# Key products of the first two input tiles moved in among the value products, in an encoder layer on eight cores

## The diff under test

For input tiles 0 and 1 the key products of the first pair of heads are made in the value stage, each in three column pieces (256, 80 and 336), from two weight slices of 64 KB loaded for themselves and split by ScalarE and VectorE; the key stage leaves these two tiles out. Banks 6 and 7 thus hold key sums from the start, and the sums of squares go to bank 5, 6 and 7 in three pieces, with three square roots instead of two, which are awaited before the sample values go to bank 5. The first piece of the input is issued ahead of the first half of the first weight tile. The products of ones before the first input are 7 instead of 9.

```diff
--- before.py
+++ after.py
@@ -76,7 +76,9 @@
 FIRST_TILES, FIRST_KS = 2, 2
 FIRST_X = C_KEYS + FIRST_TILES * P
 
-WARM_UP = 9
+WARM_UP = 7
+
+SQUARE_SUMS = ((5, P, 0, 384), (6, HALF_KEYS, 384, 154), (7, HALF_KEYS, 538, 154))
 
 PIECES = ((0, 1), (1, 2), (2, 4), (4, 6), (6, 8))
 
@@ -191,7 +193,11 @@
     bias = [late(f"bias{s}", [KEYS]) for s in range(2)]
     prob = [late(f"prob{s}", [KEYS]) for s in range(2)]
     xg_own = at("xg_own", [KT, U_COLS], ("late", o))
-    v_raw = [at(f"v_raw{i}", [KT * P], ("late", o + 4 * KT * U_COLS + i * SLOT)) for i in range(W_K0 - W_V)]
+    o_raw = o + 4 * KT * U_COLS
+    v_raw = [at(f"v_raw{i}", [KT * P], ("late", o_raw + i * SLOT)) for i in range(W_K0 - W_V)]
+    o_first = o_raw + (W_K0 - W_V) * SLOT
+    k_raw = [at(f"k_raw{k}", [P], ("late", o_first + 4 * P * k)) for k in range(FIRST_KS)]
+    k_part = [[at(f"k_part{k}{i}", [P], ("late", o_first + 4 * P * (FIRST_KS + 2 * k + i)), F32R) for i in range(2)] for k in range(FIRST_KS)]
     pt = late("pt", [KEY_TILES, 2, P])
     kt = at("kt", [PAIRS, ALL_KEYS], ("keys", 0))
     x_sqr = [at(f"x_sqr{s}", [XC], ("q", s * XCB)) for s in range(2)]
@@ -286,6 +292,7 @@
         back_mm, sample_put = sem("back_mm"), sem("sample_put")
         map_mm, pool_put = sem("map_mm"), sem("pool_put")
         post_sq, post_y, post_sum = sem("post_sq"), sem("post_y"), sem("post_sum")
+        first_k_in, first_k_high, first_k_low = [sem(f"first_k_in{k}") for k in range(FIRST_KS)], sem("first_k_high"), sem("first_k_low")
         ones_made, ss_high, ss_low, both_roots = sem("ones_made"), sem("ss_high"), sem("ss_low"), sem("both_roots")
         norm_mm, norm_root, norm_inv = sem("norm_mm"), sem("norm_root"), sem("norm_inv")
         gains_made, x_gained, rooted, n_sq, n_sum = sem("gains_made"), sem("x_gained"), sem("rooted"), sem("n_sq"), sem("n_sum")
@@ -390,10 +397,11 @@
                 sp.dma_start(k_new[j, :, OWN_P:OWN_P + DEC], kt[:, j, KEYS:ALL_KEYS]).then_inc(k_out, 16)
 
 
+            load_first_x(0)
             sp.dma_start(v_raw[0][:, 0:D_ATTN], w_stream[W_V, :, 0:D_ATTN]).then_inc(first_half_in, 16)
-            load_first_x(0)
             load_rest_of_x(0)
             load_first_x(1)
+            sp.dma_start(k_raw[1][:, :], w_stream[W_K0, :, P:2 * P]).then_inc(first_k_in[1], 16)
             sp.dma_start(v_raw[0][:, D_ATTN:2 * D_ATTN], w_stream[W_V, :, D_ATTN:2 * D_ATTN]).then_inc(raw_in[0], 16)
             load_rest_of_x(1)
             for i in range(1, 4):
@@ -462,9 +470,9 @@
         @block.tensor
         def _(pe):
             def mm3(out, hi, lo, a_hi, a_lo, first, last):
-                pe.matmul(out, hi, a_hi, start=first, stop=False)
-                pe.matmul(out, hi, a_lo, start=False, stop=False)
-                return pe.matmul(out, lo, a_hi, start=False, stop=last)
+                pe.matmul(out, hi, a_hi, start=first, stop=False, skip_group_check=True)
+                pe.matmul(out, hi, a_lo, start=False, stop=False, skip_group_check=True)
+                return pe.matmul(out, lo, a_hi, start=False, stop=last, skip_group_check=True)
 
             def by_k(t):
                 return t[:, :].rearrange("p (k n) -> p k n", k=KT)
@@ -487,6 +495,13 @@
                 return mm
 
 
+            def first_keys(k, piece, w_part_of, x_part_of, first):
+
+                bank, to, lo, hi = ((6, 0, C_KEYS, FIRST_X), (6, FIRST_X - C_KEYS, FIRST_X, C_KEYS + HALF_KEYS),
+                                    (7, 0, C_KEYS + HALF_KEYS, XC))[piece]
+                pe.matmul(ps[:, bank, to:to + hi - lo], k_part[k][w_part_of][:, :], xs[:, k, x_part_of, lo:hi], start=first, stop=False,
+                          skip_group_check=True)
+
             pe.wait_ge(const_made, 1)
             for _ in range(WARM_UP):
                 pe.matmul(ps[:, 7, 0:P], ones[:, :], ones[:, :], start=True, stop=True)
@@ -496,34 +511,47 @@
 
                     pe.wait_ge(ones_made, 1)
                     pe.wait_ge(ss_low, 1)
-                    for i in range(2):
+                    for bank, to, lo, n in SQUARE_SUMS:
                         for part in range(2):
-                            mm = pe.matmul(ps[:, 6 + i, 0:XC // 2], ones_part[:, :], ss_part[part][:, i * XC // 2:(i + 1) * XC // 2],
-                                           start=(part == 0), stop=(part == 1))
+                            mm = pe.matmul(ps[:, bank, to:to + n], ones_part[:, :], ss_part[part][:, lo:lo + n],
+                                           start=(bank == 5 and part == 0), stop=(part == 1), skip_group_check=True)
                     mm.then_inc(in_mm, 1)
                 s = slot_of(W_V + k // 2)
                 half = slice(D_ATTN * (k % 2), D_ATTN * (k % 2 + 1))
                 first, last = k == 0, k == KT - 1
                 w_hi, w_lo = w_part[s + 1][:, half], w_part[s][:, half]
 
-                pe.wait_ge(wv_high if k else wv_first_high, max(k, 1))
                 t0 = 0
                 if k < FIRST_KS:
+                    pe.wait_ge(first_k_high, k + 1)
+                    pe.wait_ge(x_first, k + 1)
+                    first_keys(k, 0, 0, 0, first)
+                    pe.wait_ge(first_k_low, k + 1)
+                    first_keys(k, 0, 1, 0, False)
+                pe.wait_ge(wv_high if k else wv_first_high, max(k, 1))
+                if k < FIRST_KS:
                     t0 = FIRST_TILES
-                    pe.wait_ge(x_first, k + 1)
                     for t in range(t0):
                         pe.matmul(ps[:, t, :], xs[:, k, 0, token_tile(t)], w_hi, start=first, stop=False)
                     pe.wait_ge(x_first_low, k + 1)
+                    first_keys(k, 0, 0, 1, False)
                     for t in range(t0):
                         pe.matmul(ps[:, t, :], xs[:, k, 1, token_tile(t)], w_hi, start=False, stop=False)
                     pe.wait_ge(wv_low, k + 1)
                     for t in range(t0):
                         pe.matmul(ps[:, t, :], xs[:, k, 0, token_tile(t)], w_lo, start=False, stop=False)
                 pe.wait_ge(x_high, k + 1)
+                if k < FIRST_KS:
+                    for piece in (1, 2):
+                        first_keys(k, piece, 0, 0, first and piece == 2)
+                        first_keys(k, piece, 1, 0, False)
                 for t in range(t0, KEY_TILES):
                     pe.matmul(ps[:, t, :], xs[:, k, 0, token_tile(t)], w_hi, start=first, stop=False)
 
                 pe.wait_ge(x_low, k + 1)
+                if k < FIRST_KS:
+                    for piece in (1, 2):
+                        first_keys(k, piece, 0, 1, False)
                 for t in range(t0, KEY_TILES):
                     pe.matmul(ps[:, t, :], xs[:, k, 1, token_tile(t)], w_hi, start=False, stop=False)
                 pe.wait_ge(wv_low, k + 1)
@@ -532,6 +560,7 @@
                     if last:
                         mm.then_inc(v_mm, 1)
                 if last:
+                    pe.wait_ge(in_root, len(SQUARE_SUMS))
                     mm = sample_values(range(KT))
                 if k % 2:
                     mm.then_inc(w_used, 1)
@@ -543,14 +572,12 @@
                 hi, lo = by_k(w_part[s + 1]), by_k(w_part[s])
                 if quarter == 0:
                     pe.wait_ge(wk_low, j + 1)
-                if half == 0:
-                    if j == 0:
-                        pe.wait_ge(in_root, 2)
-                    else:
-                        pe.wait_ge(k_t, 2 * (j - 1) + c + 1)
+                if half == 0 and j:
+                    pe.wait_ge(k_t, 2 * (j - 1) + c + 1)
                 col = slice(C_KEYS + c * HALF_KEYS, C_KEYS + (c + 1) * HALF_KEYS)
                 for k in range(4 * half, 4 * half + 4):
-                    mm = mm3(ps[:, 6 + c, 0:HALF_KEYS], hi[:, k, :], lo[:, k, :], xs[:, k, 0, col], xs[:, k, 1, col], k == 0, k == KT - 1)
+                    if j or k >= FIRST_KS:
+                        mm = mm3(ps[:, 6 + c, 0:HALF_KEYS], hi[:, k, :], lo[:, k, :], xs[:, k, 0, col], xs[:, k, 1, col], j > 0 and k == 0, k == KT - 1)
                 if half:
                     mm.then_inc(w_used if c else k_mm, 1)
 
@@ -866,6 +893,7 @@
                 act.activation(warmed[:, :], eps[:, :], func).then_inc(warm, 1)
 
             act.dma_start(vec[:, :, :], vecs).then_inc(vec_in, 16)
+            act.dma_start(k_raw[0][:, :], w_stream[W_K0, :, 0:P]).then_inc(first_k_in[0], 16)
             act.wait_ge(const_made, 5)
             load_table(ACT.Sqrt)
 
@@ -882,6 +910,8 @@
                 lo = 0
                 if k < FIRST_KS:
                     lo = FIRST_X
+                    act.wait_ge(first_k_in[k], 16)
+                    copy(k_part[k][0][:, :], k_raw[k][:, :]).then_inc(first_k_high, 1)
                     act.wait_ge(first_x_in[k], 16)
                     times(xs[:, k, 0, 0:lo], x_raw[:, k, 0:lo], vec[:, G_PRE, k:k + 1]).then_inc(x_first, 1)
                 if k == 1:
@@ -903,8 +933,8 @@
             split_keys(0)
 
             act.wait_ge(in_mm, 1)
```

(9 more changed lines are left out.)

## What the kernel has to compute

```python
def trunk_layer(x, p, mixer, ...):
    h = rmsnorm(x, g_mix_pre)
    qkvu = jnp.einsum("btd,de->bte", h, w_in)      # 1024 -> 4 * 512
    q = qkvu[..., :D_ATTN].reshape(B, T, N_HEADS, HEAD_DIM)
    k = qkvu[..., D_ATTN:2 * D_ATTN].reshape(B, T, N_HEADS, HEAD_DIM)
    v = qkvu[..., 2 * D_ATTN:3 * D_ATTN].reshape(B, T, N_HEADS, HEAD_DIM)
    u = qkvu[..., 3 * D_ATTN:]
    attn, pool, state = mixer(q, k, v, u)
    mix = jnp.einsum("bte,ed->btd", jnp.concatenate([attn, pool], axis=-1), w_out)
    x = x + rmsnorm(mix, g_mix_post)
    hf = jnp.einsum("btd,df->btf", rmsnorm(x, g_ff_pre), w_ff1)
    ff = jnp.einsum("btf,fd->btd", jnp.square(jax.nn.relu(hf)), w_ff2)
    x = x + rmsnorm(ff, g_ff_post)
    gate = jax.nn.sigmoid(jnp.einsum("btd,de->bte", x, w_ple_gate))
    ple = gate * jnp.einsum("btp,pd->btd", p, w_ple)
    x = x + rmsnorm(ple, g_ple_post)
```

## Baseline

| | before |
|---|---|
| median of 3 executions | 262.99 us (262.72 to 264.3) |
| profiled execution, its time | 263.12 us |
| its span on the slowest core | 261.1 us (259.6 to 261.1 over the cores) |
| TensorE products busy | 254.7 us, 98% |
| TensorE weight loads busy | 241.1 us, 92% |
| VectorE, ScalarE, GpSimd busy | 87.2, 66.8, 25.6 us |
| granted TensorE clock of the cores | 0.996 to 1.000 |
| DMA rate in the first two fortieths of the span | 135 and 260 GB/s |

### One profiled run, no edit

The page is one execution under the profiler, slowest core; times in us unless marked ns, Lnnn a source line. Parts: engine busy times, 40 slices in busy tenths (PEclk is TensorE's granted clock), DMA queues, the critical chain, the costliest instruction groups (busy, mean ns, idle before and its releaser), DMA issues.

```text
span 261.1 us, 4856 instructions; the slowest of 8 cores (259.6 to 261.1 us)
## 1 busy us (share of the span) xinstructions
PE 254.7 (98%) x2087; PEld 241.1 (92%) x2087; DVE 87.2 (33%) x195; ACT 66.8 (26%) x130; POOL 25.6 (10%) x43
## 2 busy tenths in 40 slices
PE   7999999999999999999999999999999999999993
PEld 6678889999989988999999999999999999999992
DVE  2589781025642526029143000000000000026554
ACT  3698370013432353412112000000000000014142
POOL 3154000003800000200700000000000000000000
PEclk9999999999999999999999999999999999999999
DMA  6999999887554949999999999999999995000002
GB/s 135 260 319 297 288 268 315 252 219 227 119 132 156 242 82 315 311 343 331 325 348 316 307 321 317 349 330 330 325 311 321 347 330 204 3 0 0 3 0 83
DMA packets 21956, 61.87 MB, mean 237 GB/s; under 512 B 4112, under 2 KB 6672, under 8 KB 21680
## 3 DMA queue, kind: packets, MB, share of 16 engines
q1 hardware_dynamic: 21648, 61.41, 75.7%
q10 hardware_dynamic: 288, 0.16, 0.2%
HBM read 60.30 MB, written 1.26 MB: 236 GB/s over the span
## 4 chain that ended last, share of the span: by engine, by line
PE 94%; DMA 2%; DVE 2%; issue 0%; SPq 0%; ACT 0%; DVEq 0%
PE ps L679 33%; PE ps L817 22%; PE ps L561 6%; PE ps L465 4%; PE ps L467 4%; PE ps L466 4%; PE ps L524 3%; PE ps L528 3%; PE ps L531 3%; DMA x_raw<-x_t 2%; PE ps L590 2%; PE ps L620 2%; PE ps L605 2%; PE ps L739 1%; PE ps L486 1%; PE ps L745 1%
## 5 line engine op out<-in xcount | busy, mean ns | idle before, releaser
L679 PE MATMUL ps<-xg,w_raw 128*128 128x132 f32 x592 | 70.6, 276 | 0.0
L679 PEld LDWEIGHTS ps<-xg,w_raw 128*128 128x128 f32 x592 | 68.5, 190 | 0.1
L817 PE MATMUL ps<-hid,w_raw 128*128 128x132 f32 x512 | 61.2, 276 | 0.0
L817 PEld LDWEIGHTS ps<-hid,w_raw 128*128 128x128 f32 x512 | 59.3, 190 | 0.0
L1242 DVE SCALAR_TENSOR_TENSOR hr<-ps,rf 128x264 f32<-128x264 f32 x16 | 6.7, 430 | 73.0 <-PE ps L679 72.5
L994 ACT ACTIVATE hid<-hr 128x264 f32<-128x264 f32 x16 | 6.6, 423 | 74.9 <-DVE hr L1242 74.9
L465 PE MATMUL ps<-xs,w_part 128*128 128x336 f32 x64 | 21.2, 331 | 0.0
L467 PE MATMUL ps<-xs,w_part 128*128 128x336 f32 x64 | 20.2, 316 | 0.0
L466 PE MATMUL ps<-xs,w_part 128*128 128x336 f32 x64 | 20.2, 316 | 0.0
L561 PE MATMUL ps<-xg_own,w_raw 128*128 128x132 f32 (+1 forms) x128 | 16.3, 289 | 0.0
L561 PEld LDWEIGHTS ps<-xg_own,w_raw 128*128 128x128 f32 x128 | 16.2, 190 | 0.0
(11 more groups left out here) (148 smaller groups left out, 269.6 us busy)
## 6 DMA issues: line engine op xcount, KB each, us to landing
w_raw<-w_stream SPq DMA_DIRECT2D x94, 512.0 KB, 15.6
bias<-bias_p SPq DMA_DIRECT2D x8, 320.0 KB, 4.3
x_raw<-x_t SPq DMA_DIRECT2D x6, 346.0 KB, 10.7
v_raw<-w_stream SPq DMA_DIRECT2D x3, 512.0 KB, 9.9
kc<-cache_k SPq DMA_DIRECT2D x1, 1024.0 KB, 9.2
vc<-cache_v SPq DMA_DIRECT2D x1, 1024.0 KB, 12.3
xa<-x_t SPq DMA_DIRECT2D x1, 528.0 KB, 14.5
v_raw<-w_stream SPq DMA_DIRECT2D x2, 256.0 KB, 5.3
```

The source lines that it names most:

```text
L679: mm = pe.matmul(out, w[:, k, :], right(k), start=(first and k == ks[0]), stop=(last and k == ks[-1]), skip_group_check=shared)
L817: mm = pe.matmul(out_at(1, m), w[:, k, :], hid[:, KT * c + k, :], start=(opens and k == 0), stop=(closes and k == KT - 1), skip_group_chec ...
```

## Timing with the edit

The edit cost 0.6% of the run time.

| | before | after |
|---|---|---|
| median | 263.32 us (7 executions) | 265.08 us (6 executions, 264.99 to 265.49) |
| ratio to before | | 1.006, 95% interval 1.0033 to 1.0087 |
| profiled execution, its slowest core's span | 261.1 us | 263.0 us |
| its spans over the cores | 259.6 to 261.1 us | 260.2, 260.3, and six from 262.2 to 263.0 us |

The change makes the kernel slower by about 1.8 us. Executions in which a die ran at a lower clock throughout, and two more that took over 1.5% longer than the fastest of their kernel (each told at its run), are left out of the medians, ratios and counts here.

The account below looks back on a forecast made before the run. TensorE was taken to bound the kernel, at 98% of the span. Terms of 0.6 + 0.35 - 0.25 - 0.15, about 0.5 us saved, gave 262.5 us, range 261.2 to 264.0.

Parts of the forecast that it names:

- the weight of the clock: Opening: with 14 instructions on ones TensorE may run first real products slowly, losing 1 to 1.5 us, 263.7 us; chance one in four.
- The sum of the prediction: Opening: 0.6 us gaps plus 0.35 us pieces, less 0.25 us slice and 0.15 us thin products; about 0.5 us saved.
- that the first product hardly moves and that this is hidden before the wait at 7.9 us: Opening: slice's copy precedes the first scaled input; first product hardly earlier, if at all, hidden before the wait; no cost counted.
- The filling of idle time: Opening: moved key products of input tiles 0 and 1 fill TensorE's gaps, about 0.6 us, and part of a wait, 0.35 us.
- gaps, pieces and thin products: Value products: small gaps filled 0.6 us, 256-column key pieces fill 0.35 us of a wait, 80-column pieces cost perhaps 0.15 us.
- the slice's delay of the rest of the input: Opening: a 64 KB slice travels ahead of the rest of tile 0's input on another queue, costing 0.25 us.
- the forecast gain: Whole kernel: about 0.5 us saved, from idle time filled in the opening.
- the three square roots (no wait behind them): Three roots instead of two, awaited before the sample values, have over 2 us to end; no cost counted.
- the saving reaching the end (no new wait later): After the opening TensorE has no wait until the last steps, so the saving of about 0.5 us should arrive undiminished.

## Review

### Why the prediction was wrong

The forecast was 0.5 us faster, 262.5 us, and the kernel became 1.8 us slower, 265.1 us.

**The main cause is TensorE's clock in the opening.** In the changed kernel six of eight cores make their first real products at 1.2 GHz (628 ns for a product of 512 columns, 0.43 us apart) and rise to 2.4 GHz (393 ns, 0.23 us apart) only between 10 and 12 us. They lose about 2 to 2.8 us: their spans are 262.2 to 263.0 us, against 260.2 and 260.3 us for the two cores of the same execution that were at the upper level from the start. The engine had done 14 instructions on ones (7 products), all at the lower level and over at 4.35 us, and had then been idle up to 5.8 to 6.5 us. With 13 products of ones and nothing else changed, no core span of 40 was at or over 261.5 us (37 of 48 with 7), and the kernel took 263.7 us, a ratio of 1.0011 (0.9997 to 1.0024) to the kernel before. That is about 1.4 us of the 1.8 us, from an edit that touches none of the key products. (One more execution with 13 took 268.0 us, when one core's first input came over 2 us late and found the clock at the lower level.) The Trainium skill's page "TensorE: Matmul & The Clock Gate", section "What's actually happening", says that the lower level is the default and that activity releases it; the trace agrees, as all products of ones with 7 took 421 ns or more, and in the kernel before the first at 274 ns came, on three of eight cores, only behind some 3 us of them. The same section says that the number of slow products varies from run to run of one kernel; the cores of one execution here differ in the same way, two fast and six slow.

**The step that failed was the weight of the clock.** The sum of the prediction (idle time filled, less two small costs) put it at nothing, and it stood beside the sum as a rival with one chance in four and 263.7 us. What it went by was one core, on which some of the 18 instructions on ones were already fast, so that 14 seemed to end about at the change of level; on five of eight cores of that execution none of the 18 was. The time is that of the slowest of eight, and each of the six executions of the changed kernel had five to eight long cores. The size was low too: 1 to 1.5 us was expected to be lost, and about 2 to 2.8 us were, since the lower level lasted 4 to 6 us of unbroken products, half of which is the loss.

**Fewer products of ones are only part of the cause.** The kernel before with 7 products of ones, all else kept, took 263.5 us (ratio 1.0017, interval 0.9998 to 1.0035), although five of the eight cores of its profiled execution began at the lower level for 4 to 5 us, nearly as many as the six of the changed kernel. There a core at that level had a span only 0.7 us longer than one at the upper level (261.3 against 260.6 us in the mean), in the changed kernel 2.2 us (262.5 against 260.3 us). The old kernel has waits in that stretch (0.8 to 1.2 us on the three cores at the upper level, none on the five) that take up part of a slow start; the changed kernel has filled them, and so the whole loss reaches the end. That reading fits the traces, but no run takes the two apart.

**The later first product is another part.** The changed kernel with 9 products of ones, as many as before, still had 22 of 40 core spans long (at least 261.5 us). With 9 and the first product brought back from 6.1 to 5.6 us (weights issued first, the input scaled ahead of the slice's copy, value products ahead of key products) it was 11 of 88, and in the kernel before, at 5.5 us, 20 of 336. With the start the idle time behind the ones goes from 1.0 back to 0.4 us in the mean of the cores, but on single cores the idle time does not tell the level: with 9 products of ones and the late start, the one core at the lower level had been idle for 0.63 us and five of the others for 1.2 to 1.5 us. How a later start brings more cores to the lower level, and how the parts divide the cause, was not measured.

**A second step failed: that the first product hardly moves and that this is hidden before the wait at 7.9 us.** It moved from 5.5 to 6.1 us in the mean of the cores. ScalarE now copies the first 64 KB weight slice before it scales the first input; on the slowest core the slice landed at 5.14 us (1.18 + 3.96), while GpSimd began to read the same input at 3.64 us; on all eight cores that read came 0.8 us or more before ScalarE had the slice. Issuing the input first thus won nothing: the slice decided. No run issued the input first and copied the slice behind it, so what the earlier input is worth by itself stays open. And the delay was not hidden. The wait up to 7.94 us, 0.6 us long, belonged to the core whose trace was read; one other core had 0.3 us of it and six none at that input tile, though four of these waited 0.3 to 1.0 us at the next one. On the core that was read, ScalarE began the rest of the input at 7.25 us; of the six other cores that have this row, one began it at 7.27 us and five between 5.8 and 6.8 us. In the changed kernel a core at the upper level does not wait once after its first product, so every tenth of a later start is a tenth of the span.

**The filling of idle time came out in size, but only for the slowest core.** From the first product on the input to the sample values the changed kernel takes 31.0 to 31.1 us on the two cores at the upper level; before it was 29.7 us in the mean of the eight traced cores, to which about 2.0 us come that have left the part behind (225.2 us from there to the end before, 223.2 us after). That is 0.65 us saved (29.7 + 2.0 - 31.05), part of it clock: the four cores that began at the upper level before took 29.45 us, which leaves 0.4 us. The forecast's terms give 0.8 us for gaps, pieces and thin products, and 0.55 us with the slice's delay of the rest of the input. The later start takes 0.6 us of it back. With 11 products of ones, the run with the key products moved and the run with them back in the key stage had the same median core span, 260.7 and 260.8 us; at that start nothing of the saving can be told from zero.

With the first product brought back to 5.6 us and 9 products of ones, the executions without a long core took 262.4 to 262.6 us, 0.6 to 0.8 us below the 263.2 us of such executions of the kernel before. That is the size of the forecast gain, but not its form: the mean core span is 260.1 us in both. What fell is the longest span of an execution, from 261.1 to 260.4 us, as the cores lie closer together (259.6 to 260.5 us instead of 258.8 to 261.4 us). The prediction read its waits from one core, the slowest, which had 1.2 us of them; the other seven had 0.3 to 1.2 us. That the cores with fewer waits gained less would fit this, but was not shown. Six of the eleven executions with this early start had at least one long core and took 264.0 us or more, which is why the median shows nothing of the gain. The terms for the three square roots (no wait behind them) and for the saving reaching the end (no new wait later) also held.

### What to carry to other kernels

Before products that only keep TensorE busy ahead of the first data are taken away, look at how many of them already run at the upper clock level: where only the last few do, on some of the cores, the rest are needed. When a kernel's waits are filled with work, later starts and slow products cost their full length, so the opening must be looked at on all cores, and a chance that one core falls to the slow level must be taken for the slowest of eight. In the same way a wait read from the slowest core is not one that every core has. A copy put ahead of the first input on the same engine delays everything by the landing of its own data.

### What the runs showed of the hardware

The two clock levels did not show in the granted clock of the profile (1.00 in both cases); only the durations of one shape (628 against 393 ns) told them apart. With the same kernel the cores of one execution differ in the level: with 7 products of ones all eight made them in 3.35 or 3.36 us, none at the upper level, and two of the eight then had their first real product at the upper level. The count of long cores fell from 37 of 48 (7 products of ones) to 22 of 40 (9), 8 of 88 (11) and 0 of 40 (13; 1 of 48 with the execution of the late core). A 64 KB load issued at 1.18 us on ScalarE's queue landed after 4.0 us, later than a 138 KB load issued at 0.74 us on SyncE's, which GpSimd began to read at 3.64 us. The Trainium skill's page "DMA: Bandwidth & Descriptors", section "Issuing engines are not separate DMA queues", says that loads of all issuing engines run on the same 16 DMA engines and interleave; the trace agrees in that the small load on a queue of its own was not served ahead of the others.
